# Query groups in four parts with their sums in SBUF, the second query tile behind the second scale tile, keys and values ahead of the shift

## The edit

All eight query groups run in the four parts. Groups 0 and 1 keep their sums in PSUM; for the other six each part goes through banks 4 and 5, ScalarE copies the first part into float32 buffers in SBUF, VectorE adds the second and third and writes the fourth sum to `qT`. The second query tile is loaded behind the second scale tile and ahead of the third. K and V are made from unshifted input, behind u, and get a correction (one more row, `kv`, and additions to `kdup` and `V`); two shift rows come later (behind K and behind V), and the correction rows stand in one block in front of the attention gates. K/V weights have a slot of their own, in the buffer of the gate. The gate rows move by about one group.

```diff
-SC0, SH0, CO0, GT0 = 0, 4, 8, 12
-
-SHIFT_AT = {9: 4, 11: 5, 13: 6, 15: 7}
-GATE_AT = {22: 12, 24: 13, 29: 14, 32: 15}
+SC0, SH0, CO0, GT0 = 0, 4, 8, 13
+
+SHIFT_AT = {9: 4, 13: 5, 16: 6, 18: 7}
+GATE_AT = {23: 13, 28: 14, 30: 15, 33: 16}
 
 OUTS = [(b, h) for h in range(2) for b in range(3)] + [(b, h) for b in range(3, 8) for h in range(2)]
 FIN = [max(j for j, o in enumerate(OUTS) if o[0] == b) for b in range(8)]
 
 MIX_AT = {42: 0, 43: 1, 44: 2, 47: 3, 49: 4, 51: 5, 53: 6, 55: 7}
+
+
+
+PARTS = [(j, g) for j in range(2) for g in (2, 0, 3, 1)] + [(j, g) for j in range(2) for g in range(4, 8)]
+PARTS += [(2, g) for g in (2, 0, 3, 1, 4, 5, 6, 7)] + [(3, g) for g in (2, 3, 0, 4, 5, 1, 6, 7)]
+SUMS = [(j, g) for j, g in PARTS if g >= 2]
+
+
+def alike(i):
+
+    return sum((SUMS[k][0] == 0) == (SUMS[i][0] == 0) for k in range(i))
...
-    return g if g < 3 else (g + 1) % 2
+    return g % 2
+
+
+def done(g):
+
+    return g + 1 if g < 2 else g - 5
...
+    gate_a = arena("gatea", 8192)
+    gate_bc = part(gate_a, 0, [D], F32)
+    ring += [part(aT_a, 0, [16, 512], BF16), part(vn_a, 0, [16, 512], BF16), part(gate_a, 0, [16, 256], BF16)]
+    acc = [part(aT_a, 16384 + 4096 * i, [T], F32) for i in range(4)] + [part(gate_a, 4096 * i, [T], F32) for i in range(2)]
     kdup = own("kdup", [2, TH], BF16)
     V = own("V", [9, 128], BF16)
-    gate_bc = own("gate_bc", [D], F32)
...
-    tiles = [("q0", 0, ()), ("sc0", 1, ()), ("sc1", 2, ()), ("sc2", 3, ()),
-             ("sc3", 1, ((pe_ada, 1),)), ("q1", 2, ((pe_ada, 2),)), ("u0", 4, XD), ("u1", 3, ((pe_ada, 3),)),
-             ("sh0", 1, ((pe_ada, 4),)), ("sh1", 5, ((act_sq, 9), (pe_su, 4))), ("sh2", 1, ((pe_ada, 5),)),
-             ("sh3", 5, ((pe_ada, 6),)), ("kv", 1, ((pe_ada, 7),)), ("ga0", 5, ((pe_ada, 8),)),
-             ("ga1", 0, ((pe_ada, 9),)), ("g0", 2, ((pe_ada, 10),)), ("g1", 3, ((pe_ada, 12),)),
-             ("vs0", 1, ((pe_g, V1 + 1),)), ("vs1", 2, ((pe_ada, 13),)), ("g2", 3, ((pe_ada, 14),)),
-             ("gs0", 0, ((pe_g, VS0),)), ("g3", 3, ((pe_ada, 15),)), ("gs1", 3, ((pe_ada, 16),)),
-             ("w0", 1, ((pe_g, GS0),)), ("w1", 2, ((pe_g, GS0),)), ("w2", 0, ((pe_g, GS0 + 4),)),
-             ("w3", 3, ((pe_g, OUT0),))]
+    tiles = [("q0", 0, ()), ("sc0", 1, ()), ("sc1", 3, ()), ("q1", 2, ()),
+             ("sc2", 1, ((pe_ada, 1),)), ("sc3", 5, ((act_sq, 9), (pe_su, 4))), ("u0", 4, XD),
+             ("sh0", 1, ((pe_ada, 3),)), ("u1", 3, ((pe_ada, 2),)), ("sh1", 5, ((pe_ada, 4),)),
+             ("kv", 6, ((dve_sp, 36),)), ("sh2", 1, ((pe_ada, 5),)), ("sh3", 5, ((pe_ada, 6),)),
+             ("ga0", 1, ((pe_ada, 7),)), ("ga1", 5, ((pe_ada, 8),)), ("g0", 0, ((pe_ada, 9),)),
+             ("vs0", 3, ((pe_ada, 12),)), ("vs1", 2, ((pe_ada, 10),)), ("g1", 1, ((pe_g, done(GA0 + 3)),)),
+             ("g2", 0, ((pe_ada, 14),)), ("gs0", 1, ((pe_ada, 15),)), ("g3", 0, ((pe_ada, 16),)),
+             ("gs1", 0, ((pe_ada, 17),)), ("w0", 3, ((pe_g, done(GS0 - 1)),)), ("w1", 2, ((pe_g, done(GS0 - 1)),)),
+             ("w2", 1, ((pe_g, done(GS0 + 3)),)), ("w3", 0, ((pe_g, done(OUT0 - 1)),))]
...
+            def first_part(g):
+                for h in range(2):
+                    e.wait_ge(pe_sp, 2 * SUMS.index((0, g)) + h + 1)
+                    copy(acc[g - 2][:, sl(h, 512)], bank(4 + h), 0.125).then_inc(act_sp, 1)
...
+            def add_part(j, g):
+                last = SUMS.index((j - 1, g))
+                for h in range(2):
+                    e.wait_ge(pe_sp, 2 * SUMS.index((j, g)) + h + 1)
+                    e.wait_ge(act_sp if j == 1 else dve_sp, 2 * alike(last) + h + 1)
+                    a = acc[g - 2][:, sl(h, 512)]
+                    stt(qT[:, g, sl(h, 512)] if j == 3 else a, bank(4 + h), 0.125, a, ALU.mult,
+                        ALU.add).then_inc(dve_sp, 1)
+
+            scale(0)
+            scale(1)
+            for j in range(1, 4):
+                for g in range(2, 8):
+                    add_part(j, g)
+                    if j < 3 and g == 6:
+                        scale(j + 1)
+                if j == 3:
+                    e.wait_ge(pe_g, done(1))
+                    ts(qT[:, 1], pair(1), 0.125, None, ALU.mult, ALU.bypass).then_inc(dve_q, 1)
...
+            e.wait_ge(pe_mt, CO0 + 5)
             ts(qb, bank(7, 32, 40), 0.125, None, ALU.mult, ALU.bypass).then_inc(dve_cb, 1)
-            e.wait_ge(dve_cb, 1)
-            e.wait_ge(act_q, 4)
+            cp(kb, bank(7, 48, 50)).then_inc(dve_cb, 1)
+            cp(ub, bank(7, 40, 48)).then_inc(dve_cb, 1)
...
+            for g in range(2):
+                ts(kdup[:, g], kdup[:, g], kb[:, g:g + 1], None, ALU.add, ALU.bypass).then_inc(dve_cb, 1)
...
+            e.wait_ge(pe_vb, 1)
+            e.wait_ge(dve_v, 3)
+            stt(V, bank(6, 0, 128).unsqueeze(1).broadcast_to([128, 9, 128]), 0.5, V, ALU.mult, ALU.add).then_inc(dve_cb, 1)
...
-            wq = None
-            for j in range(4):
+            def part_of(j, g):
+                w = tile("q%d" % (g // 4))
+                n = SUMS.index((j, g)) if g >= 2 else 0
+                for h in range(2):
+                    b = 4 + h if g >= 2 else 2 * g + h
+                    if g >= 2 and n >= 1:
+                        e.wait_ge(dve_sp if SUMS[n - 1][0] else act_sp, 2 * alike(n - 1) + h + 1)
+                    for kc in range(4 * j, 4 * j + 4):
+                        e.wait_ge(dve_h, kc + 1)
+                        m = mm(bank(b), w[:, kc, sl(g % 4)], hT[:, kc, 128 + h * 512:640 + h * 512],
+                               kc == 0 or g >= 2 and kc % 4 == 0, kc == 15 or g >= 2 and kc % 4 == 3)
+                    if g >= 2:
+                        m.then_inc(pe_sp, 1)
+                if g < 2 and j == 3:
+                    m.then_inc(pe_g, 1)
+
+            def scale_row(j):
                 if j >= 1:
                     e.wait_ge(act_mr, j)
                 row("sc%d" % j, cact, 6)
+
+            def scale_cols(j):
                 if j >= 1:
                     e.wait_ge(dve_mod, 2 * j - 1)
                 cols(SC0 + j, 16 + 4 * j)
-                if j == 0:
-                    wq = tile("q0")
-                    e.wait_ge(act_ev, 9)
-                    e.wait_ge(dve_ev, 9)
-                    e.wait_ge(act_su, 3)
-                for g in range(3):
-                    for kc in range(4 * j, 4 * j + 4):
-                        e.wait_ge(dve_h, kc + 1)
-                        for h in range(2):
-                            m = mm(bank(2 * g + h), wq[:, kc, sl(g)], hT[:, kc, 128 + h * 512:640 + h * 512],
-                                   kc == 0, kc == 15)
-                    if j == 3:
-                        m.then_inc(pe_g, 1)
+
+            scale_row(0)
+            scale_cols(0)
+            e.wait_ge(act_ev, 9)
+            e.wait_ge(dve_ev, 9)
+            e.wait_ge(act_su, 3)
+            for i, (j, g) in enumerate(PARTS):
+                if i == 4:
+                    scale_row(1)
+                    scale_cols(1)
+                if g == 6 and 1 <= j < 3:
+                    scale_row(j + 1)
+                if g == 7 and 1 <= j < 3:
+                    scale_cols(j + 1)
+                part_of(j, g)
...
-                if g == K0:
-                    if kc == 2:
-                        row("u0", shc, 6)
-                    if kc == 6:
-                        e.wait_ge(dve_mod, 15)
-                        cols(CO0, 32)
-                    if kc == 9:
-                        cols(CO0 + 1, 36)
-                    if kc == 12:
-                        row("u1", shc, 4)
...
-            for g in range(3, U0):
-                fm(g, "q%d" % (g // 4), g % 4)
-            for g in range(U0, K0):
-                fm(g, "u%d" % ((g - U0) // 4), g % 4)
+            def shift_row(g):
                 if g in SHIFT_AT:
                     t = SHIFT_AT[g]
                     e.wait_ge(act_mr, t)
                     row("sh%d" % (t - SH0), cact, 6)
-            e.wait_ge(dve_mod, 13)
-            cols(SH0 + 3, 12)
-            e.wait_ge(dve_mod, 16)
-            emptied(e, 2)
-            row("q0", shc, 4)
-            row("q1", shc, 5)
-            e.wait_ge(act_mr, CO0)
+
+            for g in range(U0, K0):
+                fm(g, "u%d" % ((g - U0) // 4), g % 4)
+                shift_row(g)
...
-            for b in range(4):
+            vblock(0, bank(2 * p + 1, 0, 128))
+            e.wait_ge(dve_mod, 11)
+            cols(SH0 + 2, 8)
+            for b in range(1, 4):
                 vblock(b, bank(2 * p + 1, 128 * b, 128 * b + 128))
             vblock(8, bank(2 * p, 128, 256)).then_inc(pe_g, 1)
-            e.wait_ge(dve_cb, 1)
-            cols(CO0 + 2, 40)
             begin(V1)
             for b in range(4, 8):
                 m = vblock(b, bank(2 * pr(V1), 128 * (b - 4), 128 * (b - 3)))
             m.then_inc(pe_g, 1)
+            shift_row(V1)
+            e.wait_ge(dve_mod, 13)
+            cols(SH0 + 3, 12)
+            e.wait_ge(dve_mod, 16)
```

(157 more changed lines are left out.)

7 lines of the change are left out of this document (4 added, 3 removed).

## What the kernel has to compute

```python
mod = silu(c) @ w_ada + b_ada
shift, scale, gate = jnp.split(mod, 3, axis=-1)
h = rms_norm(x, norm_g) * (1.0 + scale[:, None, :]) + shift[:, None, :]
z = h @ w_in                      # 2048 -> 5376
q, k, v, g_attn, u, v_s, g_sgu = jnp.split(z, splits, axis=-1)   # 1024,128,128,1024,1024,1024,1024
attn = sliding_window_sink_attention(q, k, v, attn_sinks) * silu(g_attn)
sgu = chunked_spatial_gating(u, v_s, ...) * silu(g_sgu)
y = jnp.concatenate([attn, sgu], axis=-1) @ w_out
return rms_norm(x + gate[:, None, :] * y, final_g)
```

## The kernel as it stood

| | |
|---|---|
| time, median of 3 | 596.38 us (594.57 to 596.43) |
| profiled execution: time / span of its slowest core | 596.36 us / 594.8 us |
| TensorE busy | 517.4 us (87%) |
| VectorE / ScalarE / GpSimd busy | 255.4 / 184.5 / 128.9 us |
| 60 to 100 us: TensorE busy, granted clock | 28.94 of 40 us, 0.67 |
| 100 to 150 us | 45.90 of 50 us, 0.89 |
| 150 to 210 us | 60.00 of 60 us, 1.00 |
| chain that ended last | TensorE 70%, DMA 12%, VectorE 6% |

### Its profile

One profiled execution on the slowest core, in us unless ns is written; L12 is line 12 of the kernel. 1 busy time (PEld: TensorE's weight loads), 2 busy tenths in 40 slices (PEclk: granted clock), 3 DMA queues, 4 the chain that ended last, 5 costly groups with the idle time before them and its releaser, 6 DMA issues.

```text
span 594.8 us, 8763 instructions; the slowest of 8 cores (590.7 to 594.8 us)
## 1 busy us (share of the span) xinstructions
PE 517.4 (87%) x2976; PEld 246.6 (41%) x2976; DVE 255.4 (43%) x491; ACT 184.5 (31%) x532; POOL 128.9 (22%) x142
## 2 busy tenths in 40 slices
PE   0345677799999989997999999999997999999992
PEld 0332533344444446743444444444443444444441
DVE  1353211110011135133554655666767555755553
ACT  0556100100101124044554424344555244211121
POOL 5121010100000003001010020220001343577672
PEclk9999577799999989999999999999999899999997
DMA  8999999999979949999995745799562950463313
GB/s 223 224 259 234 157 156 147 164 150 164 152 102 192 142 64 147 164 155 156 156 165 79 103 62 81 91 133 168 88 90 69 189 170 1 186 237 143 141 72 141
DMA packets 61566, 85.03 MB, mean 143 GB/s; under 512 B 1274, under 2 KB 57682, under 8 KB 58196
## 3 DMA queue, kind: packets, MB, share of 16 engines
q0 software_dynamic: 55728, 55.58, 67.6%
q1 hardware_dynamic: 4612, 28.33, 13.6%
q10 hardware_dynamic: 1184, 0.57, 0.5%
HBM read 131.66 MB, written 8.39 MB: 235 GB/s over the span
## 4 chain that ended last, share of the span: by engine, by line
PE 70%; DMA 12%; DVE 6%; issue 4%; ACT 3%; POOL 2%; DVEq 0%; ACTq 0%; another core or an unknown queue 0%; POOLq 0%; SPq 0%
PE pp L779 68%; DMA ring<-w_ada 7%; DMA aT<-x 4%; DMA hTa<-ln_g 2%; PE pp L873 1%; ACT sb_P L508 1%; ACT vn L443 1%; DVE aT L556 1%; DVE pp L656 1%; POOL hTa L421 1%; DVE hTa L559 1%; DVE sb_lnst L725 1%; DVE mrow L559 1%; PE pp L800 1%; DVE sb_nmax L664 1%
## 5 line engine op out<-in xcount | busy, mean ns | idle before, releaser
L779 PE MATMUL pp<-hTa,ring 128*128 128x512 bf16 (+1 forms) x816 | 186.8, 387 | 5.8 <-DVE hTa L556 5.8
L779 PEld LDWEIGHTS pp<-hTa,ring 128*128 128x128 bf16 x816 | 78.6, 100 | 105.8 <-issue 23.6
L779 PE MATMUL pp<-ring,aT 128*128 128x512 bf16 x512 | 115.7, 385 | 5.6 <-DVE mrow L559 5.6
L779 PEld LDWEIGHTS pp<-ring,aT 128*128 128x128 bf16 x512 | 49.8, 99 | 65.9 <-issue 10.2
L499 ACT ACTIVATE sb_P<-sb_P,sb_rden 128x128 bf16<-128x128 bf16 x128 | 40.9, 390 | 97.9 <-DVE sb_rden L671 97.9
L779 PE MATMUL pp<-ring,hTa 128*128 128x512 bf16 (+1 forms) x400 | 65.7, 322 | 0.0
L508 ACT ACTIVATE sb_P<-pp,sb_nmax 128x129 bf16<-128x129 f32 x128 | 45.4, 370 | 32.1 <-DVE sb_nmax L664 32.1
L421 POOL TENSOR_TENSOR hTa<-hTa 128x512 f32<-128x512 f32 x31 | 50.9, 1658 | 13.8 <-DVE hTa L550 11.0
L779 PEld LDWEIGHTS pp<-ring,hTa 128*128 128x128 bf16 x400 | 32.5, 98 | 31.1 <-issue 3.5
L544 ACT ACTIVATE cacta<-hTa 128x512 bf16<-128x512 f32 x32 | 20.2, 631 | 63.8 <-POOL hTa L421 61.3
L800 PE MATMUL pp<-sb_ident,aT 128*128 128x128 bf16 x144 | 16.0, 299 | 25.5 <-DVE aT L556 25.5
(11 more groups left out here) (117 smaller groups left out, 480.4 us busy)
## 6 DMA issues: line engine op xcount, KB each, us to landing
ring<-w_ada POOLq DMA_DIRECT2D x10, 2048.0 KB, 41.7
ring<-w_in POOLq DMA_DIRECT2D x8, 2048.0 KB, 34.8
aT<-x SPq DMA_DIRECT2D x9, 1024.0 KB, 11.3
ring<-w_out POOLq DMA_DIRECT2D x4, 2048.0 KB, 20.7
hTa<-x SPq DMA_DIRECT2D x8, 1024.0 KB, 5.0
y<-hTa SPq DMA_DIRECT2D x7, 1024.0 KB, 4.3
vn<-w_ada POOLq DMA_DIRECT2D x2, 2048.0 KB, 40.5
aT<-w_in POOLq DMA_DIRECT2D x1, 2048.0 KB, 51.3
```

Source lines behind the costliest of these rows:

```text
L779: return e.matmul(out, lhsT=lhs, rhs=rhs, start=start, stop=stop)
```

## Timing with the edit

Run time went down by 1.1%.

The changed kernel takes 590.17 us against 596.4 us, a ratio of 0.9889 with a 95% interval of 0.9867 to 0.9910: 6.2 us faster by the medians, 6.6 by the ratio. One execution of 676.51 us, in which one die ran at a lower clock, is left out of the ratio. The profiled executions took 588.83 us (slowest core 587.3) and 596.36 us (594.8).

A forecast was written before the change was run, and what follows sets the result against it. Between 67 and 114 us TensorE was taken to be bound by the load queue, not its own work. Sum: 596.4 - 7.5 (queries) + 2.5 (keys, values, corrections) = 591.4 us, stated as 591, range 585 to 598.

The forecast's parts named there:

- Keys and values ahead of the shift: Last shift row to first attention gate group: bare correction rows, an added key/value row and longer waits cost 2.5 us.
- The holes between the scale rows: Between 67 and 114 us TensorE waits for scale tiles; all eight query groups fill this, queries ending 7.5 us earlier.
- Bank handovers: In the query parts sharing banks 4 and 5: 0.1 us for each of some 30 banks, 3 us.
- worst case: Handovers behind the second query tile stall 0.2 us each over 48 (9.6 us), correction block costs 6: about 601 us.
- From there on TensorE hardly waits: From 114.13 us, after the scale rows: query savings are kept unless later loads fall behind.
- query term: Query stage: queries end at about 148 instead of 155.7 us, 7.5 us gained, 3 us of bank handovers included.
- cost term: Last shift row to first attention gate group: 2.5 us added to a stretch of 28.56 us.

## Review

### Why the prediction was right in its total, and where not in its terms

The kernel was forecast at 591 us, 5 us below the kernel before, and took 590.2. Two causes make the measured 6.2 us: the queries, which alone made the kernel 4.2 us faster, mostly because TensorE ran fewer of them at its lower clock, and the first gate row one group later, which was worth 3.3 to 4.9 us. Keys and values ahead of the shift took 3.2 us back. The forecast had the first and the last of these and left out the second.

- **The holes between the scale rows.** The forecast was that TensorE, waiting for scale tiles 14 us apart, would fill those waits with the other query groups, and that this is kept to the end. The four-part queries are the first main cause of the measured 6.2 us. The stage from the first scale row to the first u group went from 87.29 to 81.34 us (medians of the eight cores). With the parts alone, the first gate row and keys and values in their old places (three later gate rows still one to four groups later), the kernel took 591.05 us against 595.26. With the queries whole again in the changed kernel it took 599.1 us, 8.9 us more. But the filling is not where most of it lies. Idle time in the stage fell by 1.5 us only, from 12.6 to 11.0: there are fewer waits for scale tiles and for what follows a scale row, and new ones for banks in their place. The other 4.7 us are busy time, 74.7 against 70.0 us for the same work, with a mean granted clock of 0.83 before and 0.92 after on core 0. The forecast counted this without naming it: it priced every matmul behind the third scale row at 0.226 us, read from the stretch behind the last row, while between the rows 24 matmuls took 7.38 us, 0.31 each. No run holds the clock still, so what the filling would be worth at an unchanged clock is not shown. The term was sized at 7.5 us, and the stage shows 6. The reason is the core that was read: on the slowest core before, the queries ended at 155.5 us, on the median core at 153.0. After the change that same core ended them at 147.9, as forecast (148), and the median core at 146.9.
- **Bank handovers.** The parts of six query groups pass through two PSUM banks, which ScalarE or VectorE must empty before TensorE fills them again. The forecast allowed 0.1 us for each of some 30 such banks, 3 us in all. By the program 40 follow the second query tile (its worst case counted 48, with the two groups that keep their banks). On core 0, TensorE waited 4.9 us for VectorE's sums between 94 and 147 us (0.25 + 1.69 + 0.26 + 1.69 + 0.26 + 0.20 + 0.26 + 0.26). A plain handover cost 0.20 to 0.26 us where it showed at all. Two waits of 1.69 us make 3.4 of the 4.9: VectorE scales four chunks of `hT` between its sums of two groups, and the second sum, which frees the bank, stands behind them. The chain of waits of the changed kernel, core 0 (start us, us, what):

```profile
109.49 0.67 DVE gatea L592
...
110.88 0.17 DVE hTa L589
...
111.32 0.60 DVE hTa L589 x2
...
112.18 0.51 DVE hTa L589
112.69 0.61 DVE gatea L592
113.30 0.24 issue
113.54 6.63 PE pp L841 x30
```

  L592 is a sum, L589 the scaling. TensorE goes on at 113.54, when the second sum is done.
- **Keys and values ahead of the shift.** A cost of 2.5 us was forecast, for rows that lose their cover. With this move alone undone the kernel took 586.97 us, so it costs 3.2 us. About 1.6 us lie in its own stage (91.38 against 89.79 us). The other 1.5 us lie behind it (69.34 against 67.83), where the granted clock was 0.83 in 236 to 246 us on core 3 and stays at 1.00 with the move undone; over the attention gates it was below 1.00 on all eight cores, and 1.00 on all eight with the move undone. The forecast had no term for the clock here. The move was not needed for the loads either: with it undone, TensorE waits for none of the four shift tiles.
- **"From there on TensorE hardly waits."** This step failed. TensorE was busy for 70.1 of the 73.7 us of the attention gates (medians), which hides few and long waits, and the forecast gave the moved gate rows no price. But in the kernel before TensorE waited twice at the first gate row, 1.12 us for VectorE and 2.45 us for ScalarE, which had a softmax step ahead of its copy of the row. The change put this row one group later, and both waits ended. That is the second main cause: with this one number changed in the kernel before, it took 591.1 us instead of 596.0, and with it set back in the changed kernel 593.5 instead of 590.2.

The measured change is then queries (4.2 us faster alone) plus gate row (3.3 to 4.9 us faster) less keys and values (3.2 us slower), 4.3 to 5.9 us against 6.2 measured. That the forecast total came out is luck in good part: nothing for the gate row instead of 3.3 us or more gained was offset by a query term 1.5 us too large and a cost term 0.7 us too small, and the last 1.2 us are the miss of the total (5.0 forecast, 6.2 measured).

The parts don't add up exactly: the queries are worth 4.2 us added to the kernel before and 8.9 us taken out of the changed one. With the queries whole in the changed kernel, the query stage took 88.95 us, 1.7 longer than in the kernel before, with a clock that rose later (0.74 in 116 to 122 us on core 0, against 1.00), and the stage of u, keys and values 92.88 us, 1.5 longer than in the changed kernel, again with a lower mean clock (0.965 against 0.985 by the medians, but very different from core to core in both). With the 5.95 us that the query stage had gained, these make 9.1 us against the 8.9. Why the clock fell more often there is not shown.

### What to carry to other kernels

Where TensorE waits for loads of a fixed pitch, work that needs only what has landed can fill the holes at the price of moving that work's own tile ahead. Split the stage into idle and busy time and look at the granted clock: here 4.7 of the 6 us gained were the same matmuls at a higher clock. Read the gain from the median core, not from the slowest. A small row beside a large stage costs by what stands ahead of its copy in the other engines' order: place it by their programs, since one group earlier or later was worth 3.3 to 4.9 us here. Where an engine both frees a bank and prepares the next operand, the order matters: twice TensorE waited 1.69 us for a sum that stood behind four scalings. Freeing the bank first is the thing to try; no run here did.

### What the runs showed of the hardware

- The granted clock fell although TensorE was busy for 9.04 of 10 us. In 226 to 236 us on core 3, it ran rows whose weights are 32 columns wide and matmuls with one column; in the next 10 us the mean granted clock was 0.83. Just before the block TensorE had waited 0.91 and 0.96 us and was busy for 3.13 of the 5 us from 225 to 230; with keys and values behind the shift, the same core had two such waits (0.91 and 0.99 us), then matmuls of 512 columns with full weights between the rows, and the clock stayed at 1.00. On core 4, the stretch from 226 to 240 us was granted 0.69, with TensorE busy for 13.04 of 14 us, and 235 to 245 us was granted 0.50, the lower level throughout. The Trainium skill, page TensorE: Matmul & The Clock Gate, section What's actually happening, names two levels, 1.2 and 2.4 GHz; means of 0.69 and 0.83 are stretches in which both occurred.
- All eight cores ran dense matmuls, and the mean granted clock after the change was 1.00 on each of them from 250 to 306 us. The same page, section Seeing it yourself, tells of a third level of 13/16 for a die with three or more cores in dense matmuls; no such level shows in that stretch.
- After the same wait of 4.39 us, the clock differed between cores of one execution: the same 13 matmuls of the output took 5.71 us on core 0 and 4.44 on core 1 of the kernel before. Two profiled executions can so differ by over 1 us in a stage that no edit touched.
- How far the cores lie apart depends on the kernel: with the queries whole, the slowest core ended 6.2 us behind the fastest (median of nine executions), in the kernel before 3.8 (thirteen), in the changed kernel with keys and values behind the shift 5.2 (four).
